# Score matmuls regrouped, rotary and closing statistics reordered, FFN closes spread out

## The diff under test

Four parts. In the scores step all four key products are issued first and the four masks behind them. In the mixer the closing statistics of tile p-2 move behind the rotary of tile p. In the FFN the close of a group's last tile is cut into gate and residual, statistics, centring and scaling, which stand ahead of block 0 and behind the products of blocks 0, 1 and 2; SyncE issues the next group's first two tile loads ahead of the store of that close. The last tile's down projection runs one 512-column half after the other, with gate, residual, statistics, scaling and store by halves.

```diff
             for g, qs in enumerate(GROUPS):
+                nxt = GROUPS[g + 1] if g + 1 < NG else []
+                for q in nxt[0:2]:
+                    if q != 3:
+                        load_xa(q)
                 if g:
                     store_y(qs[0] - 1)
                     load_res(qs[1])
-                nxt = GROUPS[g + 1] if g + 1 < NG else []
-                for q in nxt:
-                    if q != 3:
-                        load_xa(q)
+                for q in nxt[2:]:
+                    load_xa(q)
...
-            store_y(NQ - 1)
+            for half in range(2):
+                c = slice(half * 512, (half + 1) * 512)
+                e.wait_ge(s_y, NQ + half)
+                e.dma_start(out=y_dst(NQ - 1)[:, c], in_=res[(NQ - 1) % 2][:, c]).then_inc(d_y[(NQ - 1) % 2], 16)
...
-                        masked_scores(bank(1 + 2 * kvh), qkT[r, (t - 1) % 2, 512:640], queries, 0 if t == 1 else 1)
-                        ins = masked_scores(bank(2 + 2 * kvh), qkT[r, t % 2, 512:640], queries, 2)
-                    ins.then_inc(s_sc, 1)
+                    for n in range(2):
+                        e.matmul(out=bank(1 + 2 * kvh + n), lhsT=qkT[r, (t - 1 + n) % 2, 512:640], rhs=qkT[r, t % 2, 0:512],
+                                 start=True, stop=False)
+                for kvh in range(2):
+                    mask(bank(1 + 2 * kvh), 0 if t == 1 else 1)
+                    mask(bank(2 + 2 * kvh), 2).then_inc(s_sc, 1)
...
+                if q == NQ - 1:
+                    for half in range(2):
+                        for f in range(NF):
+                            ins = e.matmul(out=bank(b + half), lhsT=hidT[:, f, t * 128:(t + 1) * 128],
+                                           rhs=wd_sb[:, f, half * 512:(half + 1) * 512], start=(f == 0), stop=(f == NF - 1))
+                        ins.then_inc(s_dn, 1)
+                    return
...
                 e.scalar_tensor_tensor(out=xt, in0=xb(p), scalar=ALPHA, in1=f_, op0=ALU.mult, op1=ALU.add).then_inc(s_txr, 1)
-                e.wait_ge(s_txr, m)
-                if m > 1:
-                    e.wait_ge(s_rs, m - 1)
-                stats_a(xt, st, mv, s_mv)
+
+            def close_stats(p):
+                e.wait_ge(s_txr, p)
+                if p > 1:
+                    e.wait_ge(s_rs, p - 1)
+                stats_a(x1s[p % 2], st, mv, s_mv)
...
+            def close_last(q):
...
+                for half in range(2):
+                    c = slice(half * 512, (half + 1) * 512)
+                    f_ = bank(dn_bank(q) + half)
+                    e.wait_ge(s_dn, q + 1 + half)
+                    own.done(e.tensor_tensor(out=f_, in0=f_, in1=gate2[:, c], op=ALU.mult))
+                    own.settle()
+                    own.done(e.scalar_tensor_tensor(out=xt[:, c], in0=xt[:, c], scalar=ALPHA, in1=f_, op0=ALU.mult, op1=ALU.add))
+                    own.settle()
+                    own.done(e.bn_stats(out=st_[:, half * 6:(half + 1) * 6], in_=xt[:, c]))
...
                 if early:
                     rotate_qk(p)
+                if mixed(p - 2):
+                    close_stats(p - 2)
...
                     if g or f:
                         gated(g, f)
                     if g and f == 0:
-                        close_norm(qs[0] - 1)
+                        close_stats2(qs[0] - 1)
+                    if g and f == 1:
+                        close_centre(qs[0] - 1)
+                    if g and f == 2:
+                        close_scale(qs[0] - 1)
...
-            close(NQ - 1)
-            close_norm(NQ - 1)
+            close_last(NQ - 1)
```

More of the change, by code:

```diff
@@ L485, in sync_program @@
             e.wait_ge(d_okv, 34 * 16)
-            e.wait_ge(d_y[0], 16 * 9)
+            e.wait_ge(d_y[0], 16 * 10)
             e.wait_ge(d_y[1], 16 * 8)
@@ L736, in transpose_cache, with mask @@
                 ins.then_inc(s_kTcp, 1)
-            def masked_scores(b, keys, queries, mk):
-                e.matmul(out=b, lhsT=keys, rhs=queries, start=True, stop=False)
+            def mask(b, mk):
                 return e.matmul(out=b, lhsT=ident[:], rhs=mask_sb[:, mk, :].unsqueeze(1).broadcast_to([128, 4, 128]),
@@ L750, in scores @@
                 t = tile_of(p)
+                if p == SMP:
+                    e.wait_ge(s_kTc, 2)
+                    for kvh in range(2):
+                        r = slice(kvh * 64, (kvh + 1) * 64)
+                        e.matmul(out=bank(1 + 2 * kvh), lhsT=qkTs[r, 512:640], rhs=qkTs[r, 0:512], start=True, stop=False)
+                        for s in range(16):
+                            e.matmul(out=bank(2 + 2 * kvh)[:, s * 32:(s + 1) * 32], lhsT=kTc[r, s, :], rhs=qTs[r, s, :],
+                                     start=True, stop=True)
+                    for kvh in range(2):
+                        mask(bank(1 + 2 * kvh), 3).then_inc(s_sc, 1)
+                    return
                 for kvh in range(2):
                     r = slice(kvh * 64, (kvh + 1) * 64)
[L753 to L761, removed]
-                        masked_scores(bank(1 + 2 * kvh), qkT[r, (t - 1) % 2, 512:640], queries, 0 if t == 1 else 1)
-                        ins = masked_scores(bank(2 + 2 * kvh), qkT[r, t % 2, 512:640], queries, 2)
-                    ins.then_inc(s_sc, 1)
+                    for n in range(2):
+                        e.matmul(out=bank(1 + 2 * kvh + n), lhsT=qkT[r, (t - 1 + n) % 2, 512:640], rhs=qkT[r, t % 2, 0:512],
+                                 start=True, stop=False)
+                for kvh in range(2):
+                    mask(bank(1 + 2 * kvh), 0 if t == 1 else 1)
+                    mask(bank(2 + 2 * kvh), 2).then_inc(s_sc, 1)
             def values(p):
@@ L1368, in close, with close_stats2, close_centre, close_scale @@
                 e.scalar_tensor_tensor(out=xt, in0=xt, scalar=ALPHA, in1=f_, op0=ALU.mult, op1=ALU.add).then_inc(s_fz, 1)
+            def close_stats2(q):
                 e.wait_ge(s_fz, q + 1)
-                stats_a(xt, sbP[q % 2][0], sbP[q % 2][1], s_fa)
-            def close_norm(q):
+                stats_a(res[q % 2], sbP[q % 2][0], sbP[q % 2][1], s_fa)
+            def close_centre(q):
                 xt = res[q % 2]
                 e.wait_ge(d_ln, 64)
-                e.wait_ge(s_rsf, q + 1)
+                e.wait_ge(s_fa, q + 1)
                 own.done(e.scalar_tensor_tensor(out=xt, in0=xt, scalar=sbP[q % 2][1][:, 0:1], in1=lnv[:, 0, :],
                                                 op0=ALU.subtract, op1=ALU.mult))
+            def close_scale(q):
+                xt = res[q % 2]
+                e.wait_ge(s_rsf, q + 1)
                 own.settle()
@@ L1381, in close_norm @@
                                        op0=ALU.mult, op1=ALU.add).then_inc(s_y, 1)
+            def close_last(q):
+                xt = res[q % 2]
+                st_, mv_, rs_ = sbP[q % 2][0], sbP[q % 2][1], sbP[q % 2][2]
+                e.wait_ge(d_res[q % 2], 16 * (q // 2 + 1))
+                for half in range(2):
[7 more added lines that the diff above has]
+                    own.done(e.bn_stats(out=st_[:, half * 6:(half + 1) * 6], in_=xt[:, c]))
+                own.settle()
+                e.bn_aggr(out=mv_[:], in_=st_[:, 0:12]).then_inc(s_fa, 1)
+                e.wait_ge(s_fa, q + 1)
+                for half in range(2):
+                    c = slice(half * 512, (half + 1) * 512)
+                    own.done(e.scalar_tensor_tensor(out=xt[:, c], in0=xt[:, c], scalar=mv_[:, 0:1], in1=lnv[:, 0, c],
+                                                    op0=ALU.subtract, op1=ALU.mult))
+                own.settle()
+                e.wait_ge(s_rsf, q + 1)
+                for half in range(2):
+                    c = slice(half * 512, (half + 1) * 512)
+                    e.scalar_tensor_tensor(out=xt[:, c], in0=xt[:, c], scalar=rs_[:, 0:1], in1=lnv[:, 1, c],
+                                           op0=ALU.mult, op1=ALU.add).then_inc(s_y, 1)
             e.wait_ge(d_id, 16)
@@ L1459, in dve_program @@
             close_mixer(NPOS - 1)
+            close_stats(NPOS - 1)
             for g, qs in enumerate(GROUPS):
@@ L1474, in dve_program @@
                     close(q)
-                    close_norm(q)
-            close(NQ - 1)
-            close_norm(NQ - 1)
+                    close_stats2(q)
+                    close_centre(q)
+                    close_scale(q)
+            close_last(NQ - 1)
         with nc.Block() as block:
```

## The program it belongs to

```python
def _project(h, w_in, pos, sgu_g, sgu_b):
    z = h @ w_in
    q, k, v, zu, zv = jnp.split(z, ...)
    q, k = _rotary(q, pos), _rotary(k, pos)        # first 16 of 64 columns of a head
    u = jax.nn.gelu(zu)
    gv = _layer_norm(jax.nn.gelu(zv), sgu_g, sgu_b)

# mixer: 128-wide window attention with a sink, and a chunked spatial gate
a   = softmax(mask(q @ [k_prev | k_cur].T / 8), sinks) @ [v_prev | v_cur]
s   = u * (tril(w_s) @ gv + b_s)
x   = LN1(ALPHA * x + gate1 * (concat(a, s) @ w_o))
# ffn
h   = LN0(x) * (1 + scale2) + shift2
y   = LN2(ALPHA * x + gate2 * ((silu(h @ w_gate) * (h @ w_up)) @ w_down))
```

## Baseline

| what | value |
|---|---|
| time, median of 3 (lowest to highest) | 945.16 us (941.48 to 948.22) |
| profiled execution: its time, its span | 944.17 us, 942.6 us |
| busy: TensorE, VectorE, ScalarE, GpSimd | 84%, 45%, 36%, 26% |
| TensorE waiting for rotary (L727 <- L1283), 60 to 500 us | 19.1 us in 14 waits, longest 10.1 |
| TensorE waiting for w_gate's load ahead of the FFN | 19.1 us, once |
| mean granted clock of the eight cores | 0.959 to 0.972 |
| block shown below, VectorE: gate L1341, residual L1345 | from 256.41, 1.23 us; from 257.82, 1.22 us |
| statistics L1174 and L1176, then rotary L1274 to L1283 | from 259.21 to 260.81; from 260.84 to 262.03 |
| same block, ScalarE's copies of q, k, v (L1023, L1029) end at | 260.35 us |

### Profiler output for the unedited kernel

The page is one execution under the profiler, slowest core; times in us unless marked ns, Lnnn a source line. Parts: engine busy times, 40 slices in busy tenths (PEclk is TensorE's granted clock), DMA queues, the critical chain, the costliest instruction groups (busy, mean ns, idle before and its releaser), DMA issues.

```text
span 942.6 us, 15235 instructions; the slowest of 8 cores (935.0 to 942.6 us)
## 1 busy us (share of the span) xinstructions
PE 793.0 (84%) x5145; PEld 436.6 (46%) x5145; DVE 420.8 (45%) x861; ACT 338.6 (36%) x588; POOL 241.8 (26%) x349
## 2 busy tenths in 40 slices
PE   0236798988899978691999999999989998999895
PEld 0113344444444434350645564556445544654772
DVE  3212365666565665321436344533453345316415
ACT  2124467787777777420301320132014201310110
POOL 1321256656666555540000000000000000000000
PEclk9997899999999989896999999999999999999998
DMA  9999997731249711499923100400130013001101
GB/s 144 160 199 180 150 160 168 162 103 48 83 97 187 180 52 53 101 190 209 169 46 131 71 1 30 149 25 1 46 134 24 1 45 134 2 1 67 68 1 45
DMA packets 49549, 89.90 MB, mean 95 GB/s; under 512 B 10033, under 2 KB 30225, under 8 KB 49442
## 3 DMA queue, kind: packets, MB, share of 16 engines
q0 software_dynamic: 34144, 37.49, 28.1%
q1 hardware_dynamic: 15330, 51.45, 16.2%
HBM read 108.07 MB, written 20.32 MB: 136 GB/s over the span
## 4 chain that ended last, share of the span: by engine, by line
PE 57%; DMA 13%; DVE 13%; issue 6%; POOL 4%; ACT 3%; SPq 2%; another core or an unknown queue 1%; DVEq 0%; POOLq 0%; ACTq 0%
PE ps L890 17%; PE ps L871 13%; PE ps L875 12%; DMA W<-w_in 5%; PE ps L835 4%; DMA RX<-w_gate 3%; PE ps L690 3%; DVE st L1174 2%; PE ps L740 2%; PE ps L739 1%; PE ps L664 1%; DVE ps L1341 1%; DVE RX L1345 1%; DMA RR<-x1d 1%
## 5 line engine op out<-in xcount | busy, mean ns | idle before, releaser
L1159 ACT ACTIVATE sg<-ps 128x384 f32<-128x384 f32 (+1 forms) x132 | 62.0, 472 | 346.2 <-PE ps L871 346.1
L890 PE MATMUL ps<-W,RH 128*128 128x512 bf16 x748 | 162.4, 379 | 0.0
L1358 DVE TENSOR_TENSOR RH<-sg,ps 128x384 bf16<-128x384 f32 (+1 forms) x132 | 69.4, 531 | 189.3 <-PE ps L875 151.8
L690 PE MATMUL ps<-W,RX 128*128 128x512 bf16 (+1 forms) x552 | 121.7, 372 | 23.0 <-DMA W<-w_in 13.6
L890 PEld LDWEIGHTS ps<-W,RH 128*128 128x128 bf16 x748 | 73.2, 98 | 87.5
L871 PE MATMUL ps<-RH,RX 128*128 128x384 bf16 (+1 forms) x528 | 93.2, 320 | 19.1 <-DMA RX<-w_gate 19.1
L871 PE MATMUL ps<-RH,WA 128*128 128x384 bf16 (+1 forms) x528 | 94.9, 324 | 16.1 <-DVE RH L1358 16.0
L875 PE MATMUL ps<-RH,WA 128*128 128x384 bf16 (+1 forms) x528 | 93.3, 320 | 0.0
L875 PE MATMUL ps<-RH,RX 128*128 128x384 bf16 (+1 forms) x528 | 92.3, 318 | 0.0
L690 PEld LDWEIGHTS ps<-W,RX 128*128 128x128 bf16 x552 | 54.2, 103 | 76.8 <-issue 35.1
L507 POOL TENSOR_SCALAR rsP<-mvP 128x1 f32<-128x1 f32 x17 | 3.8, 221 | 307.2 <-DVE mvP L1176 307.2
(11 more groups left out here) (155 smaller groups left out, 968.3 us busy)
## 6 DMA issues: line engine op xcount, KB each, us to landing
RH<-w_ada POOLq DMA_DIRECT2D x12, 1024.0 KB, 24.8
RR<-x1d SPq DMA_DIRECT2D x24, 512.0 KB, 3.4
x1d<-RX SPq DMA_DIRECT2D x17, 512.0 KB, 4.2
yp<-RR SPq DMA_DIRECT2D x16, 512.0 KB, 2.7
RX<-xp SPq DMA_DIRECT2D x12, 512.0 KB, 7.4
xa<-x1d SPq DMA_DIRECT2D x10, 512.0 KB, 4.5
WA<-w_gate POOLq DMA_DIRECT2D x1, 2816.0 KB, 25.8
WA<-w_up POOLq DMA_DIRECT2D x1, 2816.0 KB, 29.5
```

Of the source, the lines that this page charges most:

```text
L690: ins = e.matmul(out=out[:, 0:w], lhsT=hT[:, k, :], rhs=w_in_sb[:, k, c0:c0 + w], start=(k == 0), stop=(k == 7))
L890: ins = e.matmul(out=bank(b + half), lhsT=hidT[:, f, t * 128:(t + 1) * 128], rhs=wd_sb[:, f, half * 512:(half + 1) * 512], start=(f == 0), ...
L1159: e.activation(out=sg[:, (f % 2) * 384:(f % 2) * 384 + N], in_=bank(2 * (f % 2))[:, 0:N], func=AF.Silu).then_inc(s_si, 1)
L1358: e.tensor_tensor(out=hidT[:, f, 0:N], in0=sg[:, (f % 2) * 384:(f % 2) * 384 + N], in1=bank(2 * (f % 2) + 1)[:, 0:N], op=ALU.mult).then_in ...
```

## Expected

TensorE was taken to bound both stages, busy 84% of the span. Gains of 18.5 us in the FFN, 3 in the tail and 4 in the mixer sum to 25 us: 920 us, 8 times in 10 between 908 and 932.

## Timing with the edit

New time over old: 1.0241, so slower.

The changed kernel takes 968.01 us (median of 4 runs, 964.33 to 971.74), against 945.3 us of the kernel before beside it: ratio 1.0241, 95% interval 1.0211 to 1.0271. It is slower by 2.4%. The profiled execution has a span of 963.4 us on its slowest core.

What follows compares the result with a forecast made beforehand.

Steps and rivals of the forecast that it cites:

- FFN: At the FFN's group turns, spread closes and loads ahead of the store remove nearly all of 15 + 3.5 = 18.5 us.
- Tail: After the last matmuls, 11.2 us: working by halves hides part of the close, about 8 us stay, 3 us saved.
- Scores: Mixer's eight score matmuls step at 0.22 us, not 0.32: 0.8 us in each of 17 blocks, 13 us where TensorE limits.
- The reorder: Mixer, statistics behind rotary: loop grows about 2.5 us; five or six blocks without modulation work lose 1 to 2 us net.
- The strongest way to slower: Mixer: the longer loop binds in all 17 blocks at 2.5 us, 40 us lost against 22 gained, 963 us; slower 0.02.

## Review

### Why the prediction was wrong

The prediction was 920 us, 25 us faster; measured were 968 us, 23 us slower. The main cause: **moving the mixer's closing statistics behind the rotary closed loops over the engines' queues, from one rotary to the next, and costs 54 us.** With the statistics put back and all else of the change kept, the kernel took 912.5 us, ratio 0.9669 to the kernel before, against 1.0241 with them moved; with the reorder alone in the kernel before it took 1012 us, 67 us more than before.

**FFN, right.** The prediction took 18.5 us for the spread closes and the earlier loads, and 3 us for the tail. The stage from the last weight load to the end shrank by 22.9 us, from 497.9 to 475.1 us, and TensorE's waits on the product behind 500 us went from 15.3 us to none. Which of the edits there gave how much was not tested.

**Tail, nearly.** It predicted that about 8 of 11.2 us would stay; 9.1 us stay (the last matmul ends at 954.3, the span at 963.4). VectorE was still closing the tile before, so the first half's work could not start under the second half's matmuls as early as assumed. VectorE and GpSimd of the changed kernel, in order of time:

```profile
949.25 1.28 DVE L1402 SCALAR_TENSOR_TENSOR RR<-RR,mvP,lnv 128x1024 f32<-128x1024 f32 x1
...
951.50 1.28 DVE L1410 SCALAR_TENSOR_TENSOR RR<-RR,rsP,lnv 128x1024 f32<-128x1024 f32 x1 [0.97 <-POOL rsP L515]
952.70 0.69 DVE L1422 TENSOR_TENSOR ps<-ps,gate 128x512 f32<-128x512 f32 x1
...
949.31 1.31 POOL L513 TENSOR_SCALAR rsP<-mvP 128x1 f32<-128x1 f32 x1 [45.90 <-DVE mvP L1196]
```

The first half's gate (L1422) starts at 952.70 us, 1.6 us before TensorE is done.

**Scores, right in kind.** Eight score matmuls take 1.41 us in place of 2.56 in a block where TensorE does not wait. With the statistics put back, the mixer and the weight load behind it end 9.5 us earlier than before, 435.2 in place of 444.7 us; predicted were some 13 us where TensorE is the limit.

**The reorder, the step that failed.** The prediction saw one loop: the rotary can't start until ScalarE's copy of queries, keys and values, so the statistics come some 2.5 us later, ScalarE's closing normalisation and the keys' copy behind it come later too, and the next scores need that copy. It let this loop bind in five or six blocks without modulation work, at 1 to 2 us net, gave the others room, and put the mixer at 4 us gained. Measured were 43.7 us lost. The late statistics bind almost everywhere: of the 16 stretches from one output projection to the next 14 became longer, the first seven, four of them with modulation work, by 2.8 to 3.7 us each. And the prediction followed them only as far as the keys' copy. What it left out is that they also come back, over GpSimd's and ScalarE's queues, to the copy that the rotary waits for. The chain that ended last in the changed kernel, 268 to 308 us, shows one such way round:

```profile
268.54 0.23 POOL rstd L513
...
270.02 1.25 ACT RX L1119
...
271.46 1.48 POOL RX L553
...
280.36 0.23 POOL rstd L513
...
282.16 0.04 ACT RX L995
...
283.31 0.67 ACT RX L1043
...
284.39 0.24 DVE RX L1294
...
285.56 1.21 DVE st L1194 x2
...
299.10 0.23 POOL rstd L513
...
300.62 0.45 ACT RX L995
...
302.85 0.24 DVE RX L1294
```

Closing terms (268.54; the reciprocal deviation from the statistics) let ScalarE normalise (270.02); GpSimd does LN1's gain (271.46), the gate's terms, LN1's bias and the gate values, and only then the terms of the next x (280.36). ScalarE normalises x (282.16) and then copies queries, keys and values (283.31); the rotary follows (284.39), the statistics behind it (285.56), and with them the next closing terms, at 287.29 us. The next lap goes the same way: from the gain at 290.21 us GpSimd works on, with no gap over 0.2 us, to the terms of x at 299.10. (The profile draws its chain over the scores in that lap, since it puts one of GpSimd's instructions down to VectorE.) One way round takes 18.5 us, from the rotary at 284.39 to the one at 302.85. Before, the statistics began as soon as the residual was there, the closing terms did not hang on the rotary, and a block without modulation work took 15.4 us. A second way round goes through the gate normalisation, the evacuation of the next tile and its projection to the same copy, 19.0 us where the first had been opened. The third is the loop that the prediction saw, over the keys' copy, the scores and the projections, 17.9 us where x's normalisation alone had been moved.

Blocks with modulation work lose as well: 20.4 us in place of 16.9. There the gelu waits behind the closing normalisation on ScalarE, VectorE's gate statistics wait for the gelu, and the evacuation of the modulation stands behind those; TensorE's waits on it rose from 3.4 to 14.5 us.

That these ways round carry most of the cost was tested with the statistics left behind the rotary, one move for each. With ScalarE's closing normalisation moved behind the keys' copy the kernel took 950.4 us; with GpSimd's gate terms ahead of the gain as well, 949.5 us; with the normalisation of x behind the copy, 964.4 us, and with both normalisations moved, 943.3 us. With all three moves it took 929.8 us, ratio 0.9835. The statistics' move costs 5.7% of the time before (1.0241 against 0.9669); 4.1 of these 5.7 points hang on the three orders, and no run that left one way round closed won more than 2.6. What each of them costs by itself is open: the gate terms' move was only run together with the closing normalisation's. The last 1.7 points are not settled; the waits that remain are on VectorE's products behind the statistics and on a copy of the cached keys.

TensorE's clock fell with the waits: its mean granted clock from 120 to 400 us was 0.97 before, 0.90 in the changed kernel, 0.95 with the statistics put back, and the halved step of 0.46 us for a mask shows right after a wait of 1.5 us. What that cost by itself was not measured. With the closing normalisation and the gate terms moved, two cores at 0.84 in this stretch took 948.2 and 948.4 us, another at 0.93 took 948.0; with x's normalisation alone moved, two cores at 0.81 and 0.82 took 965.5 and 965.9 us, the others, at 0.88 to 0.92, 945.0 to 957.0. That fits the chains, the first of which is held by GpSimd's queue and the second by TensorE's own work.

**The strongest way to slower, right in its sum, wrong in its chance.** The prediction named "the longer loop binds in all 17 blocks", 40 us lost against 22 gained, 963 us, and gave slower 2 in 100. Measured were 43.7 us lost up to the FFN and 22.9 gained. That the sum came out is partly luck: the reorder costs 54 us and not 40, and the regrouped scores, which this sum counts at nothing, give 9.5 us back. The chance was wrong because blocks with modulation work were given room without a look at what their VectorE and ScalarE queues would wait for.

### What to carry to other kernels

When an operation is moved behind another on an in-order engine, ask what the second one waits for, and follow the result of the moved one all the way round the other engines' queues until it reaches that wait again: if it does, the delay is not paid once per block but sets the length of the block. An operation that fills a gap ahead of a later arrival costs nothing where it stands: here statistics of 1.6 us ended 0.8 us before the copy that the rotary needs. But look at more than one block: they ended before the copy in four blocks of 13. A move that shortens the wait it aims at can still lose: TensorE's waits on the rotary were 22.5 us with the statistics ahead of it and 13.2 us with them behind. Cutting one of several such loops of like length shows little, so a small gain from one cut does not speak against the loops.

### What was not expected of the hardware

In the close of an FFN tile, GpSimd's first operation on the one column of its deviation (L513, 128x1) takes 0.22 us in all 17 closes before, and 0.86 us on average after (14.6 us in 17, median 1.31), where VectorE's centring of the tile starts just ahead of it. In one close it runs from 949.31 to 950.62 us, the centring from 949.25 to 950.53 us. The Trainium skill, page "SBUF — State Buffer", section "SBUF: two separate sides", says that the port pair shared by VectorE and GpSimd is an exclusive lock: of a GpSimd operation that reads SBUF and a VectorE operation with two SBUF inputs, as the centring is, the one that starts first holds it for its whole length and the other waits. The trace agrees, GpSimd's end coming 0.1 us after VectorE's. Moving the centring ahead of the wait for GpSimd's result so delayed that result by 1.1 us.

In the regrouped scores, four key products of 64 rows in a row, two on each half of the rows, step at 0.14 us on average, less than the 0.22 us of a 128-row product of the same width.
